# Block 1's values and four ada columns leave the prefix of a two-layer transformer kernel

### Which function is being tuned?

```python
# layer 0, mixer: projections of x by a_w_in
q, k, v = x @ W_q, x @ W_k, x @ W_v      # v is 1024 wide
gi, gf  = x @ W_i + b_i, x @ W_f + b_f   # 8 heads each
o       = sigmoid(x @ W_o)
# second block: the modulation, one vector for all tokens
mod = silu(c) @ w_ada + b_ada            # 6 x 1024 columns
```

### Which lines change?

The weights of the values go into the arena rather than the ring. The prefix computes block 0's values, the first half ahead of the scores; block 1's first half comes after the first choice's scores, the second half in slot 1 of the first window. VectorE sums three ada columns in the prefix. Four others are multiplied by TensorE directly (`ada_direct`, eight products of 512 columns): one in slot 2 of the first window, three in the second window, loaded there through the ring. The gathers into the arena's other buffers wait for these products. The two gate projections share a bank, and GpSimd starts its columns earlier.

```diff
+ARENA_HOLDERS = {1: "v_1_0", 2: "v_1_1", 3: f"ada{ADA_COLS[3]}"}
...
+        def ada_direct(j, w):
+            pe.wait_ge(sem("silu_c"), 1)
+            o = open_(f"ada{j}")
+            for k in range(KC):
+                ins = mm(o[:, :], scT[:, k:k + 1].broadcast_to([P, P]), w[:, k, :], k == 0, k == KC - 1)
+            close(ins, f"ada{j}")
...
# TensorE, prefix
-        featT("gi", w, xT, slice(0, H), KC, m=H)
-        featT("gf", w, xT, slice(H, 2 * H), KC, m=H)
-        last_use(rec, "gf")
...
+        o = open_("gates")
+        for k in range(KC):
+            for e in range(2):
+                ins = mm(o[32 * e:32 * e + H, 0:T], w[:, k, e * H:(e + 1) * H], xT[:, k, :], k == 0, k == KC - 1)
+        close(ins, "gates")
...
+        def values(tb, half):
+            if tb == 0:
+                pe.wait_ge(sem(f"v_loaded{half}"), 16)
+            tok(f"v_{tb}_{half}", xT, values_w[half], cols(tb), 512, KC)
+
+        values(0, 0)
...
-        for half in range(2):
-            w, rec = taken(ahead[f"v{half}"])
-            for tb in range(TB):
-                tok(f"v_{tb}_{half}", xT, w, cols(tb), 512, KC)
-                if tb != half:
-                    ada_sum(ADA_COLS[1 + half])
-                    ada_far(1 + half, ADA_FAR[half], ADA_COLS[1 + half])
...
+        ada_sum(ADA_COLS[1])
...
+        values(0, 1)
...
+        pq_first = load_slot(rows(a["peer_w_q"][0], 0, 512), KC, 512)
         out0(0, 0)
+        ada_sum(ADA_COLS[2])
         out0(0, 1)
...
         last_use(rec, "pq_head1")
...
+        values(1, 0)
...
# TensorE, first window
             for i in range(FIRST_SLOTS):
+                if i == 1:
+                    values(1, 1)
+                if i == ADA_LAST:
+                    pe.wait_ge(sem(f"ada_far{ADA_COLS[3]}"), 16)
+                    ada_direct(ADA_COLS[3], far)
...
# TensorE, second window
+                if tb == 0 and i >= len(ADA_POOL):
+                    j = ADA_FAR[i - len(ADA_POOL)]
+                    w, rec = take(rows(a["w_ada_2"][0], j * 512, 512), KC, 512)
+                    ada_direct(j, w)
+                    last_use(rec, f"ada{j}")
...
# GpSimd, gathers
+                if r == 0 and k in ARENA_HOLDERS:
+                    b, n = place[ARENA_HOLDERS[k]]
+                    pool.wait_ge(bank_full[b], n + 1)
...
# VectorE, before the first choice
-        ada_column(ADA_FAR[0])
-        ada_part(ADA_FAR[2])
-        ada_column(ADA_FAR[1])
         dve.wait_ge(sem("ada_acc"), len(ADA_POOL))
         for _ in choose(0):
             pass
-        ada_column(ADA_FAR[2])
```

More of the change, by code:

```diff
@@ L63 @@
 ADA_GATES = (10, 11)
+ADA_LAST = 2
+ARENA_HOLDERS = {1: "v_1_0", 2: "v_1_1", 3: f"ada{ADA_COLS[3]}"}
 SLOT = 4096
@@ L255, in free @@
         ins.then_inc(bank_free[place[name][0]], 1)
-    ada_order, ada_at = [], {}
+    ada_order, ada_at, ada_rec = [], {}, {}
     loads = []
@@ L280, in program @@
     A = dict(og0=c(H, 128), h0=c(H, 128), hT0=c(KC, P))
-    far = [c(KC, 512) for _ in range(3)]
+    c(D)
+    values_w = [c(KC, 512) for _ in range(TB)]
+    far = c(KC, 512)
     c = carve(work[:, 2304:4096])
@@ L443, in last_use, with ada_far @@
             slot_done(rec, bank_full[b], k + 1)
-        def ada_far(i, j, summed=None):
+        def ada_far(j, summed=None, vector=True):
             after = None
@@ L449, in ada_far, with ada_ring, value_w @@
                 after = (bank_full[b], k + 1)
-            aux(far[i], rows(a["w_ada_2"][0], j * 512, 512), f"ada_far{j}", after)
-            ada_order.append(j)
-            ada_at[j] = (far[i], sem(f"ada_far{j}"), 16)
+            aux(far, rows(a["w_ada_2"][0], j * 512, 512), f"ada_far{j}", after)
+            if vector:
+                ada_order.append(j)
+                ada_at[j] = (far, sem(f"ada_far{j}"), 16)
+        def ada_ring(j):
+            rec = load_slot(rows(a["w_ada_2"][0], j * 512, 512), KC, 512)
+            s = rec["slot"]
+            ada_order.append(j)
+            ada_at[j] = (ring[:, s, :].rearrange("p (k n) -> p k n", k=KC), slot_loaded[s], rec["loaded"])
+            ada_rec[j] = rec
+        def ada_direct(j, w):
[4 more added lines that the diff above has]
+            close(ins, f"ada{j}")
+        def value_w(half):
+            aux(values_w[half], rows(win, A_V + half * 512, 512), f"v_loaded{half}")
         def ada_late(i, j):
@@ L464, in ada_sum @@
             close(mm(o[:, :], ones[:, :], w[:, KC - 1, :]), f"ada{j}")
+            if j in ada_rec:
+                last_use(ada_rec[j], f"ada{j}")
         def rows_first(r, i):
@@ L532, in _ @@
         ahead = {nm: load_slot(rows(win, c0, 512), KC, 512) for nm, c0 in (("q", 0), ("k", H * QK))}
-        ada_far(0, ADA_COLS[0])
-        ahead["v0"] = load_slot(rows(win, A_V, 512), KC, 512)
-        featT("gi", w, xT, slice(0, H), KC, m=H)
-        featT("gf", w, xT, slice(H, 2 * H), KC, m=H)
-        last_use(rec, "gf")
-        ahead["v1"] = load_slot(rows(win, A_V + 512, 512), KC, 512)
-        for i in (1, 2):
-            ada_far(i, ADA_COLS[i])
+        ada_far(ADA_COLS[0])
+        ada_ring(ADA_COLS[1])
+        o = open_("gates")
[3 more added lines that the diff above has]
+        close(ins, "gates")
+        last_use(rec, "gates")
+        value_w(0)
+        value_w(1)
+        ahead["og0"] = load_slot(rows(win, A_O, 512), KC, 512)
         pe.wait_ge(sem("consts"), 1)
@@ L545, in _ @@
                 featT(f"{nm}{ch}", w, xT, slice(ch * P, (ch + 1) * P), KC)
-                if nm == "k" and ch == 1:
-                    ada_sum(ADA_COLS[0])
-                    ada_far(0, ADA_COLS[3], ADA_COLS[0])
             last_use(rec, f"{nm}3")
-            ahead[f"og{x}"] = load_slot(rows(win, A_O + x * 512, 512), KC, 512)
+            if nm == "q":
+                ahead["og1"] = load_slot(rows(win, A_O + 512, 512), KC, 512)
+        out_w = {0: load_slot(rows(a["a_w_out"][0], 0, 512), KC, 512)}
+        ada_sum(ADA_COLS[0])
+        ada_far(ADA_COLS[2], ADA_COLS[0])
         pe.wait_ge(sem("gates"), 1)
@@ L581, in turn_heads @@
                 close(ins, f"hT_{tb}_{g}")
-        out_w = {}
         def out0(tb, half):
@@ L609, in _ @@
                     close(ins, f"mS0_{p}")
-        for half in range(2):
-            w, rec = taken(ahead[f"v{half}"])
-            for tb in range(TB):
-                tok(f"v_{tb}_{half}", xT, w, cols(tb), 512, KC)
-                if tb != half:
-                    ada_sum(ADA_COLS[1 + half])
-                    ada_far(1 + half, ADA_FAR[half], ADA_COLS[1 + half])
-            last_use(rec, f"v_1_{half}")
-            out_w[half] = load_slot(rows(a["a_w_out"][0], half * 512, 512), KC, 512)
+        ada_sum(ADA_COLS[1])
+        out_w[1] = load_slot(rows(a["a_w_out"][0], 512, 512), KC, 512)
+        aux(lnp[:, :, :], a["lnp"][0, 0], "lnp")
+        values(0, 1)
         for half in range(2):
@@ L625, in _ @@
             m_out(0, g, lambda h, s: A["tm0"][:, h % 2, h // 2, :])
-        ow = [taken(ahead[f"og{half}"]) for half in range(2)]
         def gated(tb, half, ks=range(KC)):
             nm = f"og_{tb}_{half}"
-            tok(nm, xT, ow[half][0], cols(tb), 512, KC, ks=ks)
+            w, rec = taken(ahead[f"og{half}"])
+            tok(nm, xT, w, cols(tb), 512, KC, ks=ks)
             if tb == 1:
@@ L634, in gated @@
                 if ks[-1] == KC - 1:
-                    last_use(ow[half][1], nm)
+                    last_use(rec, nm)
         gated(0, 0)
         gated(0, 1)
-        ada_sum(ADA_COLS[3])
-        ada_far(0, ADA_FAR[2], ADA_COLS[3])
         gated(1, 0, range(0, 4))
@@ L643, in _ @@
         gated(1, 0, range(4, 8))
+        pq_first = load_slot(rows(a["peer_w_q"][0], 0, 512), KC, 512)
         out0(0, 0)
+        ada_sum(ADA_COLS[2])
         out0(0, 1)
-        aux(lnp[:, :, :], a["lnp"][0, 0], "lnp")
-        ada_sum(ADA_FAR[0])
         gated(1, 1)
+        keys = load_slot(a["keysT"][0].unsqueeze(1), 1, 2048)
+        ada_far(ADA_COLS[3], ADA_COLS[2], vector=False)
         key_w = {}
@@ L680, in _ @@
         transposes("xT1", xt, KC, 0, x_ready[0], X_MIX)
-        ada_sum(ADA_FAR[1])
         await_T("xT1", 0)
-        w, rec = take(rows(a["peer_w_q"][0], 0, 512), KC, 512)
-        keys = load_slot(a["keysT"][0].unsqueeze(1), 1, 2048)
+        w, rec = taken(pq_first)
         for h in range(UH):
@@ L689, in _ @@
             close(ins, f"pq_head{h}")
-            if h == 0:
-                ada_sum(ADA_FAR[2])
             moved(pe, f"pq_head{h}")
@@ L700, in _ @@
         last_use(rec, "pq_head1")
-        for half in range(2):
-            held.discard(place[f"og_1_{half}"][0])
+        values(1, 0)
         def start(r):
@@ L929, in first_slots @@
             for i in range(FIRST_SLOTS):
+                if i == 1:
[3 more added lines that the diff above has]
+                    ada_direct(ADA_COLS[3], far)
+                if i == 4:
+                    for half in range(2):
+                        held.discard(place[f"og_1_{half}"][0])
```

(49 more changed lines are left out.)

### Where does the old version spend its time?

One profiled execution on the slowest core, in us unless ns is written; L12 is line 12 of the kernel. 1 busy time (PEld: TensorE's weight loads), 2 busy tenths in 40 slices (PEclk: granted clock), 3 DMA queues, 4 the chain that ended last, 5 costly groups with the idle time before them and its releaser, 6 DMA issues.

```text
span 2098.4 us, 27287 instructions
## 1 busy us (share of the span) xinstructions
PE 1668.7 (80%) x10706; PEld 1388.1 (66%) x10706; DVE 1211.0 (58%) x3085; ACT 935.6 (45%) x1352; POOL 652.2 (31%) x629
## 2 busy tenths in 40 slices
PE   7987678657689787568887765767986888999998
PEld 5456557656668586456757654557883887688694
DVE  2898866776885556974555688654544334252212
ACT  2115644545555634554564445555653343243000
POOL 4943424334433223433333333542231321000000
PEclk9998788856799887779999767888997989999999
DMA  9959999999999999999999999999999999875975
GB/s 363 375 198 418 393 366 411 415 415 393 415 400 414 413 401 413 413 406 415 413 414 413 407 409 417 412 400 401 407 412 391 423 422 403 274 280 203 362 257 201
DMA packets 190591, 795.19 MB, mean 379 GB/s; under 512 B 14168, under 2 KB 32208, under 8 KB 121856
## 3 DMA queue, kind: packets, MB, share of 16 engines
q0 software_dynamic: 76144, 544.55, 63.4%
q1 hardware_dynamic: 113744, 248.26, 31.9%
q10 hardware_dynamic: 576, 0.66, 0.1%
HBM read 792.37 MB, written 1.05 MB: 378 GB/s over the span
## 4 chain that ended last, share of the span: by engine, by line
PE 44%; DMA 31%; DVE 15%; ACT 5%; POOL 3%; issue 3%; DVEq 0%; SPq 0%; ACTq 0%
PE bank L409 33%; DMA arena<-in_uv,eidx 22%; PE bank L719 10%; DVE arena L2317 6%; DMA ring<-in_w_in_2r 4%; DMA ring<-in_peer_w_q 3%; POOL arena L1567 3%; ACT arena L1582 2%; DMA ring<-in_w_out 2%; DVE y_tok L2243 1%; ACT L1582 1%; DVE y_tok L2239 1%; DVE y_tok L2279 0%; DVE y_tok L2280 0%; ACT mid_region L1582 0%
## 5 line engine op out<-in xcount | busy, mean ns | idle before, releaser
L719 PE MATMUL bank<-ident,arena 128*128 128x128 f32 x4096 | 654.2, 325 | 308.6 <-ACT arena L1582 308.5
L1567 POOL DMA_INDIRECT arena<-in_uv,eidx x512 | 553.1, 1080 | 1074.6 <-PE bank L719 955.1
L2317 DVE CUSTOM_DVE_ANT_0 arena<-arena,x_tok 128x1024 f32<-128x1024 f32 x512 | 619.9, 1224 | 415.1 <-DMA arena<-in_uv,eidx 411.3
L719 PEld LDWEIGHTS bank<-ident,arena 128*128 128x128 f32 x4096 | 580.7, 170 | 380.2 <-ACT arena L1582 366.6
L1582 ACT ACTIVATE arena<-arena,coef 128x1024 f32<-128x1024 f32 x512 | 559.6, 1141 | 99.9 <-DVE coef L2328 99.6
L409 PE MATMUL bank<-xT,ring 128*128 128x128 f32 (+3 forms) x3872 | 461.6, 287 | 39.3 <-DMA ring<-in_peer_w_q 17.0
L409 PEld LDWEIGHTS bank<-xT,ring 128*128 128x128 f32 (+2 forms) x3872 | 444.1, 192 | 55.4 <-DMA ring<-in_peer_w_q 17.7
L1582 ACT ACTIVATE glu<-dots 128x2 f32<-128x2 f32 x256 | 51.9, 203 | 557.7 <-DVE dots L2317 556.0
L409 PE MATMUL bank<-ring,xT 128*128 128x512 f32 (+3 forms) x384 | 157.6, 563 | 9.5 <-DMA ring<-in_w_in_2r 7.0
L1582 ACT ACT_TABLE_LOAD x123 | 157.8, 1283 | 3.0 <-PEq L2960 0.8
L409 PE MATMUL bank<-ring,mid_region 128*128 128x512 f32 (+2 forms) x424 | 127.0, 463 | 17.4 <-DMA ring<-in_w_out 16.0
(11 more groups left out here) (301 smaller groups left out, 1169.5 us busy)
## 6 DMA issues: line engine op xcount, KB each, us to landing
ring<-in_w_in_2r SPq DMA_DIRECT2D x16, 2048.0 KB, 21.5
ring<-in_peer_w_q SPq DMA_DIRECT2D x14, 2048.0 KB, 29.4
ring<-in_w_ffn_down SPq DMA_DIRECT2D x10, 2048.0 KB, 9.1
arena<-in_w_ada SPq DMA_DIRECT2D x9, 2048.0 KB, 17.2
ring<-in_ple_w_gate SPq DMA_DIRECT2D x8, 2048.0 KB, 25.1
ring<-in_a_w_in SPq DMA_DIRECT2D x6, 2048.0 KB, 22.8
ring<-in_w_ffn_gate SPq DMA_DIRECT2D x8, 1408.0 KB, 11.8
ring<-in_w_ffn_up SPq DMA_DIRECT2D x8, 1408.0 KB, 11.4
```

Source lines behind the costliest of these rows:

```text
L719: ins = nc.tensor.matmul(bank(f"pe{l}_{tb}_{c // 4}")[:, (c % 4) * P:(c % 4 + 1) * P], gath[:, s, D + c * P:D + (c + 1) * P], ident[:, :], ...
L1567: pool.indirect_dma_start(gath[:, i % SLOTS, :], None, a["uv"], bass.IndirectOffsetOnAxis(ap=eidx[:, tb, i:i + 1], axis=0)).then_inc(sem(f ...
L2317: v.tensor_tensor_reduce(out=gath[:, s, 0:D], in0=gath[:, s, 0:D], in1=xt[:, tb, :], scale=1.0, scalar=0.0, op0=ALU.mult, op1=ALU.add, acc ...
```

### How long did it take before?

| what | before |
|---|---|
| time, median of 3 runs | 2100.37 us (2099.66 to 2101.66) |
| the profiled execution's own time, its span | 2100.16 us, 2098.4 us |
| TensorE, VectorE, ScalarE, GpSimd busy | 80%, 58%, 45%, 31% of the span |
| HBM read | 792.37 MB, 378 GB/s over the span |
| shares of the chain that ended last | PE 44%, DMA 31%, DVE 15%, ACT 5% |

### Faster or slower?

Run time stayed within half a per cent, up by 0.29%.

| what | before | after |
|---|---|---|
| time, median of 7 runs | 2100.37 us (2099.61 to 2101.66) | 2107.37 us (2100.95 to 2112.12) |
| ratio of after to before | | 1.0029, 95% interval 1.0016 to 1.0043 |
| the profiled execution's own time, its span | 2100.16 us, 2098.4 us | 2100.95 us, 2099.2 us |
| TensorE, VectorE, ScalarE, GpSimd busy | 80%, 58%, 45%, 31% | 80%, 56%, 45%, 32% |
| chain that ended last | PE 44%, DMA 31%, DVE 15%, ACT 5% | PE 44%, DMA 32%, DVE 12%, ACT 5% |

The change made the kernel slower by 0.29%. The ratio in the table is the one on record; the plain quotient of the two medians is 1.0033.

What follows compares the result with a forecast made beforehand. The prediction took TensorE to bound the prefix and the DMA the stretch after it (share 1.01 from 560 to 700 us). Loads of 15.4 us less an 11 us lead gave +4 us: 2104 us, between 2089 and 2114.

Steps and rivals of the forecast that it cites:

- First gather near 128 us, 20 us earlier: Prefix: two 7.03 us products and a 5.47 us column sum leave before the expert choice, so gathers start 20 us earlier.
- Only 11 us of it reach the first turning of rows: End of prefix: gather pairs two to four wait for three 7 us products; turning moves from 170.27 to near 159.
- Three columns cost 15.4 us in the second window: Second window: three weight columns, 6.3 MB, load where the DMA has no idle time; at 407 GB/s, 15.4 us.
- TensorE's 20 us of products hide behind transfers: Second window: TensorE's 20 us of products for the moved columns should mostly hide behind transfers.
- The sum of +4 us: Whole kernel: 15.4 us of moved loads less the 11 us lead kept at the first turning, +4 us.
- The strongest way to the other side: Full 20 us reach the first refill, loads fill second-window pauses: near 2092 us; chance of faster by over 0.2%: 0.32.

### Why was the prediction right, and where not?

**The main cause.** The kernel became slower because the changed count of opened PSUM banks put the first column sums of the second window into the banks of the first window's row sum, which ScalarE had yet to move; its program has the rows of two more pairs ahead of that. TensorE stood 8.70 us, the DMA fell to a share of 0.74 for 20 us, and the lost transfers were not made up by the last gather, 1,200 us later. With only the banks moved apart the changed kernel took 0.9995 of the time before (0.9983 to 1.0007); with only the banks made to meet, the kernel before took 1.0037 (1.0023 to 1.0050). The rest of the change, a prefix that starts the gathers 22 us earlier and three columns loaded later, comes to nothing that can be measured.

**The forecast** was 2104 us, within 2089 to 2114, with slower as the likeliest; 2107.37 us was measured. The direction and the range hold, but the direction is owed to chance: the sum missed the cause above, and without it (the changed kernel with other banks) the measured sum is about -1 us (-3.6 to +1.5), not +4.

- *First gather near 128 us, 20 us earlier.* It came at 125.77, 22.2 us earlier. Counting what leaves TensorE's and VectorE's line ahead of the choice (14 us of products and 5.47 us of VectorE) was right.
- *Only 11 us of it reach the first turning of rows, since the next pairs of gathers wait for three more products.* Right at that place, though from a row read one pair off: 170.27 us is the second pair's turning, the first stood at 166.33 and came at 154.85 after, 11.5 us earlier. The hold is real: the seventh gather, which waits for the column's product, had a lead of 9.4 us left, the ninth, the first into a used buffer, 12.2. But the lead did not stay there. It was 16.4 us at the 65th gather and 12.8 at the first of the second window; three other kernels that are the same in the first window had 16.4, 12.2 and 17.4 there. What makes it grow was not tried.
- *Three columns cost 15.4 us in the second window, where the DMA is full.* Borne out. With two of the three loads left out the kernel took 9.4 us less (give or take 4) where 10.3 were expected, and with the banks apart the lead in the gathers fell by 13.5 us while the loads came.
- *TensorE's 20 us of products hide behind transfers.* Right: with seven eighths of them left out the time did not fall (1.0040 times the kernel before, against 1.0029 with them).
- *The sum of +4 us.* This step failed, twice in opposite directions. The lead where the loads begin was taken to be that of the first turning, 11 us; it was 12 to 17 (16.4 in the kernel without the wait), which makes the sum about zero. And a term was missing, the wait for a bank, which put some 7 us on top (1.0029 against 0.9995, give or take 4 us). The forecast took TensorE's work as durations in a row and did not follow who owns which bank.
- *The strongest way to the other side, about 2092 us, with the values hidden in TensorE's idle time and the loads in pauses of the second window.* Neither was there: the first refill came 12.2 us earlier, not 20, and the DMA share from 560 to 700 us, in the second window, was 1.01 before as it is 1.02 after. For the figure of 2092 the forecast gives no sum.

That the prefix gained nothing can be read without any experiment, in bytes. By 480 us both kernels had moved 179 MB and left about 30 us of DMA time idle; the shorter prefix had simply put 6.3 MB off. On the wait, the Trainium skill, page "Perfetto Trace Analysis", section "Matmuls", says that independent groups of matmuls should rotate through different PSUM banks so that one's evacuation overlaps the next one's products. This trace agrees, by the case where it fails: the rotation came round to a bank still waiting for its evacuation, and TensorE stood 8.70 us.

What stays open: why the seven runs of the changed kernel spread over 11 us where the seven of before spread over 2. It need not come from the change, since 24 runs of the kernel before, beside the later experiments, spread over 12. The changed kernel's profiled execution was 6.9 us behind at the last gather and ended 0.8 us behind; from the last gather to the end the six traces of this case take 333 to 339 us. The granted clock differs in places there (from 1880 to 1900 us it was 0.87 before and 1.00 after), but that it accounts for the difference is not shown. Nor was the other way out of the wait tried, to let ScalarE move the row sum ahead of the next rows.

### What carries over to other kernels?

Where transfers bound the body of a kernel, count a change of its head in bytes and in the DMA's idle time, not in how early the body starts: work put off into a full stretch is paid back there (here 15.4 us by the sum, against a lead of 12 to 17). And a change in how many buffers are handed out in turn moves every later owner; after such an edit, look for the places where a long-held buffer is given back and see who gets it next, because an engine that works in order stops everything behind that wait. Moving the bank counter by two was worth as much as the whole change had lost.

### What did the runs show of the hardware?

The DMA moved more in the gather windows than its mean of 379 GB/s suggests: 410 GB/s from 540 to 1760 us, and up to 424 GB/s in stretches of 20 us, at a share of 1.01. The Trainium skill, page "DMA: Bandwidth & Descriptors", section "Where 436 GB/s comes from", names 435 GB/s as the ceiling of the ports and about 358 GB/s as the limit of the memory for one core; here, with one core at work, the rows agree with the first and lie above the second.
